# Moving layer 1's modulation row and the gMLP gate into the projection stage of a two-layer transformer kernel

## What was changed

`front` handles only layer 0's 12 blocks, and goes on to turn 24 for the spectrum. Layer 1's 12 blocks are loaded in `project` by GpSimd's queue into a ring of two; VectorE multiplies and adds the eight slices of a block into one total, TensorE sums the total over partitions by a product with ones, VectorE adds the bias, and GpSimd's queue stores the row. The products run in the order v, g, u, q, k, tiles are transposed one ahead of the v products, and the gate's statistics, small products and gating move from `mix` into `project`; the transposes of the gate stay in `mix`, with two banks.

```diff
+PROJECT_ORDER = (2, 4, 3, 0, 1)
-ALL_MOD_BLOCKS = 2 * MOD_BLOCKS
+LAST_TURN = 24
 def front(nc, m, a):
-    turns = range(ALL_MOD_BLOCKS + 1)
+    turns = range(LAST_TURN + 1)
...
-            for b in range(4, ALL_MOD_BLOCKS + 2):
+            for b in range(4, MOD_BLOCKS + 2):
...
-            if b < ALL_MOD_BLOCKS:
+            if b < MOD_BLOCKS:
                 pe.wait_ge(m.front_landed[b % FRONT_RING], 16 * (b // FRONT_RING + 1))
...
 def project(nc, m, a):
-    products = [(0, "q", f) for f in range(4)] + [(1, part, f) for f in range(4) for part in ("k", "kc")]
-    products += [(2, "v", t) for t in range(TT + CT)] + [(3, "u", t) for t in range(TT)] + [(4, "g", t) for t in range(TT)]
+    first_row_after = 7
+    products = [(0, "v", t) for t in range(TT + CT)]
+    products += [(1, "g", t) for t in range(TT)] + [(2, "u", t) for t in range(TT)]
+    products += [(3, "q", f) for f in range(4)] + [(4, part, f) for f in range(4) for part in ("k", "kc")]
...
+        @block.gpsimd
+        def _(pool):
+            for b in range(MOD_BLOCKS + 1):
+                if b < MOD_BLOCKS:
+                    if b >= 2:
+                        pool.wait_ge(m.mod_total_ready, b - 1)
+                    pool.dma_start(mod_ring[:, b % 2], modulation_block(a, 1, b)).then_inc(m.mod_block_landed[b % 2], 16)
+                if b >= 1:
+                    if b == 1:
+                        pool.dma_start(bias[:], a["mod_b"][1:2, 0:HALF]).then_inc(m.mod_bias1_landed, 16)
+                    pool.wait_ge(m.mod_row1_ready, b)
+                    pool.dma_start(m.mod_saved[:, (b - 1) * HALF:b * HALF], row[:]).then_inc(m.mod_row1_stored, 16)
+                    if b < MOD_BLOCKS:
+                        pool.dma_start(bias[:], a["mod_b"][1:2, b * HALF:(b + 1) * HALF]).then_inc(m.mod_bias1_landed, 16)
+            pool.wait_ge(m.mod_row1_stored, 16 * MOD_BLOCKS)
...
         def _(dve):
             modulate_rows_vector(m, dve, h, TT + CT)
+            def add_block(b):
+                dve.wait_ge(m.mod_block_landed[b % 2], 16 * (b // 2 + 1))
+                if b >= 2:
+                    dve.wait_ge(m.mod_total_summed, b - 1)
+                out = total[:, b % 2, :]
+                for k in range(KT):
+                    w = mod_ring[:, b % 2, k, :]
+                    if k == 0:
+                        last = dve.tensor_scalar(out, w, m.cond_own[:, 0:1], None, ALU.mult)
+                    else:
+                        last = dve.scalar_tensor_tensor(out, w, m.cond_own[:, k:k + 1], out, ALU.mult, ALU.add)
+                    if k < KT - 1:
+                        m.vector.link(dve, last)
+                last.then_inc(m.mod_total_ready, 1)
+            def finish_row(b):
+                dve.wait_ge(m.mod_bias1_landed, 16 * (b + 1))
+                dve.wait_ge(m.mod_total_summed, b + 1)
+                if b >= 1:
+                    dve.wait_ge(m.mod_row1_stored, 16 * b)
+                is_scale = b * HALF // D in (1, 4)
+                dve.scalar_tensor_tensor(row[:], m.psum[0:1, row_bank, :], 1.0 if is_scale else 0.0, bias[:], ALU.add, ALU.add).then_inc(m.mod_row1_ready, 1)
...
+            dve.wait_ge(m.rows_transposed, m.turned_before + 2 * (TT + 1))
+            for b in range(MOD_BLOCKS + 1):
+                if b < MOD_BLOCKS:
+                    add_block(b)
+                if b >= 1:
+                    finish_row(b - 1)
+                if b == 7:
+                    gate_moments()
+                if b == 9:
+                    normalise_gate()
...
+            for t in range(TT):
+                gate(t)
         def _(pe):
-            for t in range(TT + CT):
-                pe.wait_ge(m.rows_ready, m.rows_before + t + 1)
-                transpose_tile_tensor(m, pe, h[:, t % 2, :], t)
-            pe.wait_ge(m.columns_ready, m.turned_before + 2 * (TT + CT))
+            turn(0)
             for i, (n, what, j) in enumerate(products):
+                if what == "v":
+                    if j + 1 < TT + CT:
+                        turn(j + 1)
+                    pe.wait_ge(m.columns_ready, m.turned_before + 2 * (j + 1))
...
                 mm.then_inc(m.proj_ready, 1)
+                b = i - first_row_after
+                if 0 <= b < MOD_BLOCKS:
+                    pe.wait_ge(m.mod_total_ready, b + 1)
+                    if b >= 1:
+                        pe.wait_ge(m.mod_row1_ready, b)
+                    pe.matmul(m.psum[0:1, row_bank, :], m.ones[:, 0:1], total[:, b % 2, :], start=True, stop=True).then_inc(m.mod_total_summed, 1)
+                if i in (18, 20, 22, 24):
+                    mix_groups((18, 20, 22, 24).index(i))
...
 def mix(nc, m, a):
             bias_scores(0)
-            gate(0)
             bias_scores(1)
-            gate(1)
+            invert_sum(0)
             bias_scores(2)
-            invert_sum(0)
-            gate(2)
-            gate(3)
...
             scores(pe, 0)
-            pe.wait_ge(m.mix_consts_landed, 48)
-            mix_groups(pe, 0)
-            mix_groups(pe, 1)
-            turn_groups(pe, 0)
+            for t in range(TT):
+                turn_groups(pe, t)
             scores(pe, 2)
-            mix_groups(pe, 2)
-            turn_groups(pe, 1)
-            mix_groups(pe, 3)
-            turn_groups(pe, 2)
-            turn_groups(pe, 3)
```

More of the change, by code:

```diff
@@ L166, with modulation_block @@
 SPECTRUM_UNITS = 16
-def modulation_block(a, b):
-    return a["mod_w"][b // MOD_BLOCKS, b % MOD_BLOCKS]
+def modulation_block(a, layer, b):
+    return a["mod_w"][layer, b]
 def modulation_rows(b):
-    if b < MOD_BLOCKS:
-        return [(b + min(b, MOD_CTX_BLOCKS) + who, who) for who in range(2 if b < MOD_CTX_BLOCKS else 1)]
-    return [(b + MOD_CTX_BLOCKS, 0)]
+    return [(b + min(b, MOD_CTX_BLOCKS) + who, who) for who in range(2 if b < MOD_CTX_BLOCKS else 1)]
 def front(nc, m, a):
-    turns = range(ALL_MOD_BLOCKS + 1)
+    turns = range(LAST_TURN + 1)
     with ExitStack() as scope:
@@ L209, in load_weights @@
         def load_weights(sp, b):
-            sp.dma_start(ring[b % FRONT_RING], modulation_block(a, b)).then_inc(m.front_landed[b % FRONT_RING], 16)
+            sp.dma_start(ring[b % FRONT_RING], modulation_block(a, 0, b)).then_inc(m.front_landed[b % FRONT_RING], 16)
         def load_bias(sp, b):
[L213 to L218, removed]
+            source = a["mod_b"][0:1, b * HALF:(b + 1) * HALF]
+            sp.dma_start(bias[:, b % 2, :], source.to_broadcast([P, HALF])).then_inc(m.mod_bias_landed[b % 2], 16)
         @block.sync
@@ L237, in _ @@
                 sp.dma_start(decay[:, t, :], a["decay"][t * P:(t + 1) * P, :]).then_inc(m.decay_landed[t], 16)
-            for b in range(4, ALL_MOD_BLOCKS + 2):
+            for b in range(4, MOD_BLOCKS + 2):
                 for group_ready in m.mod_group_ready:
                     sp.wait_ge(group_ready, b - FRONT_RING + 1)
-                if b < ALL_MOD_BLOCKS:
+                if b < MOD_BLOCKS:
                     load_weights(sp, b)
                 else:
[L245 to L249, removed]
+                    n = b - MOD_BLOCKS
+                    load_block(m, sp, PROJECT_FIRST + n, a["ab_w_in"][PROJECT_ORDER[n]])
+                sp.wait_ge(m.mod_row_taken, modulation_rows(b - 4)[-1][0] + 1)
+                load_bias(sp, b - 2)
                 if b == 4:
@@ L257, in _ @@
                     sp.dma_start(decay[:, t % 2, :], a["decay"][t * P:(t + 1) * P, :]).then_inc(m.decay_landed[t % 2], 16)
[L258 to L268, removed]
+            sp.dma_start(m.ident[:], a["ident"]).then_inc(m.setup_landed, 16)
+            sp.dma_start(m.ranks[:], a["ranks"]).then_inc(m.setup_landed, 16)
+            sp.wait_ge(m.filter_ready, 4 * TT)
+            for t in range(1, TT):
+                sp.dma_start(m.x[:, t, :], a["x"][0, t * P:(t + 1) * P, :]).then_inc(m.setup_landed, 16)
+            sp.wait_ge(m.highest_stored, 32)
+            sp.dma_start(m.x[:, 0, :], a["x"][0, 0:P, :]).then_inc(m.setup_landed, 16)
         def modulation_tensor(pe, b):
-            if b < ALL_MOD_BLOCKS:
+            if b < MOD_BLOCKS:
                 pe.wait_ge(m.front_landed[b % FRONT_RING], 16 * (b // FRONT_RING + 1))
@@ L284, in modulation_broadcast @@
         def modulation_broadcast(pe, b):
-            if b >= 1:
+            if 1 <= b <= MOD_BLOCKS:
                 pe.wait_ge(m.mod_parts_taken, b)
@@ L360, in modulation_vector @@
         def modulation_vector(dve, n):
-            if n < ALL_MOD_BLOCKS:
+            if n < MOD_BLOCKS:
                 for group_ready in m.mod_group_ready:
@@ L366, in modulation_row_vector @@
         def modulation_row_vector(dve, n):
-            if n >= 1:
+            if 1 <= n <= MOD_BLOCKS:
                 b = n - 1
-                is_scale = (b % MOD_BLOCKS) * HALF // D in (1, 4)
-                cols = slice(b % MOD_BLOCKS * HALF, (b % MOD_BLOCKS + 1) * HALF)
+                is_scale = b * HALF // D in (1, 4)
```

(133 more changed lines are left out.)

22 lines of the change are left out of this document (2 added, 20 removed).

## The program it belongs to

```python
mod = (silu(c) @ mod_w[i] + mod_b[i])            # both layers, 1 x 6144, from 24 MB of weights each
h, h_ctx = modulate(x, sh1, sc1), modulate(ctx, csh1, csc1)   # 512 and 256 rows
# layer 0
p = h @ w_in                                     # columns: q, k, v, u, gv, 512 each
u, gv = gelu(p[..., u_cols]), gelu(p[..., gv_cols])
k_ctx, v_ctx = h_ctx @ w_in[:, k_and_v_cols]
a = neighbourhood_attention(q, k, v, k_ctx, v_ctx, rpb)
mixed = einsum('gpq,bnqgc->bnpgc', w_s, normalize(gv)) + b_s   # per 128-token chunk, 4 groups
y = concat([a, u * mixed]) @ w_out
```

## Baseline

| what | value |
|---|---|
| time, median of 3 runs | 3585.91 us (3581.87 to 3593.31) |
| time of the profiled execution | 3582.96 us |
| its span | 3580.9 us |
| TensorE busy | 3014.5 us (84%) |
| VectorE busy | 2233.9 us (62%) |
| ScalarE busy | 1038.2 us (29%) |
| GpSimd busy | 1313.4 us (37%) |
| DMA | 1227.96 MB, mean 343 GB/s |

### Its profile

The page is one execution under the profiler, slowest core; times in us unless marked ns, Lnnn a source line. Parts: engine busy times, 40 slices in busy tenths (PEclk is TensorE's granted clock), DMA queues, the critical chain, the costliest instruction groups (busy, mean ns, idle before and its releaser), DMA issues. The chain is left out here.

```text
span 3580.9 us, 30190 instructions
## 1 busy us (share of the span) xinstructions
PE 3014.5 (84%) x7748; PEld 1312.2 (37%) x7748; DVE 2233.9 (62%) x5028; ACT 1038.2 (29%) x3111; POOL 1313.4 (37%) x1112
## 2 busy tenths in 40 slices
PE   7999899899997777777778989889998787778776
PEld 2344454344442232232223444334443232223222
DVE  4320568666666777676664366766666676667667
ACT  1011442233333333333331000333333333333332
POOL 0000323444444445544540000444444444554553
PEclk9999999999999999999999999899999999999999
DMA  8921217999999999999994112999999999999997
GB/s 341 381 87 51 88 71 296 421 421 421 418 421 420 416 393 422 422 410 422 422 422 172 71 59 94 388 421 421 422 416 421 416 399 422 422 422 412 422 422 329
DMA packets 173014, 1227.96 MB, mean 343 GB/s; under 512 B 20082, under 2 KB 22131, under 8 KB 32174
## 3 DMA queue, kind: packets, MB, share of 16 engines
q0 software_dynamic: 147456, 1073.81, 72.5%
q1 hardware_dynamic: 23122, 148.69, 10.8%
q10 hardware_dynamic: 2332, 4.22, 0.3%
HBM read 1220.32 MB, written 6.32 MB: 343 GB/s over the span
## 5 line engine op out<-in xcount | busy, mean ns | idle before, releaser
L1438 PE MATMUL psum<-weight_ring,ctx_cols 128*128 128x512 f32 x2048 | 960.6, 613 | 248.5 <-ACT ctx_cols L1314 248.3
L1181 DVE CUSTOM_DVE_ANT_0 weight_ring<-weight_ring,xm_rows 128x1024 f32<-128x1024 f32 x512 | 624.6, 1225 | 357.9 <-DMA weight_ring<-in_peer_uv,current 319.9
L1138 POOL DMA_INDIRECT weight_ring<-in_peer_uv,current x480 | 581.0, 1210 | 656.8 <-PE psum L1438 588.2
L1438 PEld LDWEIGHTS psum<-weight_ring,ctx_cols 128*128 128x128 f32 x2048 | 377.8, 193 | 795.6 <-ACT ctx_cols L1314 404.2
L1438 PE MATMUL psum<-mod_rows,ctx_cols 128*128 128x512 f32 x1024 | 508.8, 621 | 112.1 <-ACT ctx_cols L1314 112.1
L1306 ACT ACTIVATE dots<-dots 128x2 f32<-128x2 f32 x512 | 104.1, 203 | 1696.6 <-DVE dots L1181 1696.6
L1438 PE MATMUL psum<-rows_ring,ctx_cols 128*128 128x512 f32 x1024 | 497.9, 609 | 99.4 <-ACT ctx_cols L1314 99.3
L1181 DVE CUSTOM_DVE_ANT_0 rows_ring<-rows_ring,xm_rows 128x1024 f32<-128x1024 f32 x256 | 314.0, 1226 | 222.9 <-DMA rows_ring<-in_peer_uv,current 197.2
L1181 DVE CUSTOM_DVE_ANT_0 mod_rows<-mod_rows,xm_rows 128x1024 f32<-128x1024 f32 x256 | 313.9, 1226 | 212.9 <-DMA mod_rows<-in_peer_uv,current 196.8
L1138 POOL DMA_INDIRECT mod_rows<-in_peer_uv,current x240 | 292.2, 1218 | 324.4 <-PE psum L1438 285.9
L1138 POOL DMA_INDIRECT rows_ring<-in_peer_uv,current x240 | 286.4, 1193 | 288.2 <-PE psum L1438 255.1
(11 more groups left out here) (243 smaller groups left out, 2802.2 us busy)
## 6 DMA issues: line engine op xcount, KB each, us to landing
wq<-in_peer_wq SPq DMA_DIRECT2D x32, 1024.0 KB, 9.1
weight_ring<-in_mod_w SPq DMA_DIRECT2D x12, 2048.0 KB, 11.8
front_ring<-in_mod_w SPq DMA_DIRECT2D x12, 2048.0 KB, 12.0
weight_ring<-in_hy_w_in SPq DMA_DIRECT2D x6, 2048.0 KB, 7.5
weight_ring<-in_ab_w_in SPq DMA_DIRECT2D x5, 2048.0 KB, 7.5
weight_ring<-in_peer_uv,current POOLq DMA_INDIRECT x480, 12.3
spectrum_saved<-ctx_cols ACTq DMA_DIRECT2D x16, 256.0 KB, 8.0
weight_ring<-in_ab_w_out SPq DMA_DIRECT2D x2, 2048.0 KB, 8.1
```

The lines of the kernel that those rows point to most:

```text
L1138: pool.indirect_dma_start(out=ring[slot], out_offset=None, in_=table, in_offset=bass.IndirectOffsetOnAxis(ap=index, axis=0)).then_inc(m.ro ...
L1181: dve.tensor_tensor_reduce(out=u, in0=u, in1=m.xm[:, t, :], scale=1.0, scalar=0.0, op0=ALU.mult, op1=ALU.add, accum_out=dots[:, n % RING:n ...
L1438: mm = pe.matmul(m.psum[:, 2 * (t % 2) + half, :], diagonal[:, slot, :], v_part[slot][:, half * HALF:(half + 1) * HALF], start=False, stop ...
```

## Forecast, written ahead of the run

The prediction took serial load, addition and row rounds of some 16 us to bound the projection, against TensorE's 7 us a product. Terms -32 + 92 - 6 = +54, taken as +47, gave 3633 us, range 3606 to 3660.

## Measured

The edit cost 1.4% of the run time.

The changed kernel takes 3635.45 us (median of 4 runs, 3629.35 to 3640.84) against 3586.4 us: a ratio of 1.0142, 95% interval 1.0124 to 1.0159. It is 49 us slower.

The account below looks back on a forecast made before the run.

Parts of the forecast that it names:

- the ring of two overlaps nothing: Projection: GpSimd's load of block b+1 waits for row b-1, which VectorE finishes only after adding block b.
- a round of load, addition, row and issues: Projection: load 7.5 us, additions 5.6 with links, sum and row about 1.2, issues about 2; some 16 us.
- The front: Layer 1's modulation leaves twelve turns, about 2.6 us each; projection begins near 166 us instead of 198.87: 32 us won.
- The projection: TensorE waits for rows after each of twelve products; 277 us instead of 185, 92 more, net of the 3 won.
- The gain at the start: Projection: beginning after two tiles instead of six wins some 3 us, as other transposes go between products.
- The first row: Projection: layer 1's first modulation row is done about 75 us after the projection begins.
- the rest behind the last sum: End of the projection: some 42 us of products and gate work follow the last sum, at 235 us.
- The attention: Mixing stage: first scores wait for table load and 2.1 us mask as before; gate work behind goes, estimated 6 us.
- The forecast's terms: Whole kernel: -32 front, +92 projection, -6 gate work in the mixing stage give +54; +47 taken for smaller issue costs.

## Review

### Why the prediction was right, and where it was not

**Main cause, as forecast.** The forecast was that the ring of two overlaps nothing, because GpSimd's load of the next block stands behind its wait for a row that VectorE finishes only after adding the block before; that a round of load, addition, row and issues takes 16 us; and that TensorE, which needs 7 us for a product, waits through ten of them. The trace has rounds of 15.9 us, VectorE idle for 88 us before ten landings, and a projection of 270.7 us instead of 185.4. With the load issued ahead of that wait and nothing else changed, VectorE's wait for loads fell to 12 us, rounds took 8.8 us and the kernel 3569.39 us: 66 us less than the change, and 17 us less than before. With seven eighths of the additions left out, rounds fell by 4.9 us, so load and addition do stand in series. The serial load is what makes the change slower; the order of the products and the gate in the projection, without the moved row, gain (3577.01 us, 0.9977 of before).

**The front: 32 us forecast, 40.9 measured.** The forecast took a spectrum unit at its busy time of 3.70 us, out of the 6.32 us of a turn. Without layer 1's modulation units follow each other 3.43 us apart, as the next matmuls start before the last have ended, so twelve turns give 12 x (6.32 - 3.43) = 35 us. From the first spectrum unit to the first modulation of a tile the kernel before took 99.8 us and the changed kernel 64.35, which is 35.5 us less; every further run took one or the other, by the front that it had. The other 5.4 us lie ahead of the first unit and are no part of the change: it began at 99.05 us before and at 93.66 after, and between 93.7 and 101.3 us over all seven profiles. TensorE's clock differs there. From 50 to 60 us the granted clock was 0.50 of full speed in the execution of before, the level of 1.2 GHz, and 1.00, 2.4 GHz, in that of after; the same two groups of eight matmuls took 7.19 and 6.37 us in the one, and 3.96 and 3.70 us in the other. In the one of before TensorE had stood idle for 3.35 us until 48.72, waiting for a block, before the clock fell at 50 us, and it rose near 63.6 us, after 15 us of matmuls without a gap.

**The projection: +92 us forecast, +85.3 measured.** The gain at the start was sized too low: the first product began 6.7 us after the first modulation instead of 16.8, and the four transposes put between products took 0.9 us each, so 6.6 us were won there and not 3. The first row was done 69 us after the projection began; the forecast said 75, though its own terms (16.8 us less the 3 won, eight products of 7 us, 1.2 us for sum and row) add up to 71. The rounds (16 us forecast, 15.9 measured) and the rest behind the last sum (42 forecast, 42.5 measured) had the right length. Inside the round misses cancelled: in one of 15.65 us, the load took 7.8 us (7.5 forecast), the additions 5.9 (5.6), the row 0.7 (1.2 with the sum, which was ready long before and is no part of the round), and the way to the next load's issue 1.3 (2, as GpSimd's issues took 0.5 us each and not 1.2). The forecast had an addition at half of the 1.23 us of a tile twice as wide; it took 752 ns.

**The attention: -6 us forecast, -6.8 measured.** As forecast, the mask of the first table sets its start, and only the gate's work behind it is gone: VectorE takes the first masked scores 12.3 us after the stage's start in both kernels, and the first transposes follow 12.9 us later before and 6.2 us later after.

**Missed: the stages behind.** The forecast had them unchanged; in the profiles they took 9 us more. With the 32 bytes of the conditioning tile put into the kernel before and nothing else, it took 3592.77 us, 1.0021 of before (1.001 to 1.0032): 6.4 us come from the moved tiles alone. In all five profiles with these 32 bytes the stretch behind the attention's first transposes took 3180.4 to 3189.5 us, against 3171.4 in that of before. The gathers' 131,072 packets of 8 KB lasted 316.3 ns on average in the changed kernel and 315.6 in the kernel before; over 16 DMA engines that makes an estimated 8192 x 0.7 ns = 6 us. Executions of one kernel spread by some 12 us, so the remaining 3 are not told apart from that. With 64 bytes instead of 32 the changed kernel took 3597.01 us and the packets 311.5 ns, by which the same estimate gives 39 us, of 38 measured. So 38 of the 49 us were also won back by moving tiles alone, with the serial loads in place and the attention beginning at the same time: the two are separate prices.

**The sum.** The forecast's terms gave +54, lowered to +47 for cheaper issues; the measured +49 is -40.9 + 85.3 - 6.8 + 9.0 = +46.6 in the profiles, to within their spread. That the total came out close owes something to misses that cancel: more won in the front and up to the first row, and more lost behind.

### What to carry to other kernels

A ring of two overlaps transfers only if the issuing engine's own stream lets the next load go out while the block before is in use: read that stream for waits on results of the current block, and put the loads ahead of them. Count a round in series as load, use, hand-over and issue, and compare it with the pace of the engine that waits. When a change adds a small tile ahead of large ones, time the kernel before with that tile alone, and compare how long the gathers' packets last, since the shift can cost or win nearly as much as the change.

### What the runs showed of the hardware that was not expected

Where the gathers' targets lie in the on-chip memory changes the rate of the gathers. With everything behind one tile moved by 32 bytes the kernel before took 1.0021 of its time; with a shift of 64 bytes instead of 32 the changed kernel fell from 3635.45 to 3597.01 us, the rate in the gathers' slices rising from some 420 to 427 GB/s. The share of the gathers' 8 KB packets that lasted 309 ns was 20% in the kernel before and with 32 bytes, and 98.7% with 64; the rest mostly took 311 to 321 ns. In the built programs the two rings that moved start 192, 224 and 0 bytes past a multiple of 256 in these three cases. A quarter of the gathers go to the tile of the modulation rows, which did not move and starts 128 bytes past such a multiple; as 98.7% of all packets were short in the last case, its packets were short too. So of the four places 0 and 128 were fast, and 192 and 224 slower; over all packets the mean fell from 315.6 and 316.3 to 311.5 ns.

The Trainium skill, "DMA: Bandwidth & Descriptors", How a descriptor splits into AXI transactions, says that a transfer that does not start at a multiple of 256 bytes begins with a transaction from the multiple below it, whose bytes ahead of the start are fetched unused and still cost time. The rings that became fast do start at such a multiple, but the tile at 128 bytes past one was as fast, so as a rule for a gather's target this case does not bear it out, and the mechanism stays open.

On VectorE the time of an instruction does not halve with its columns: an addition or multiplication of two 128x1024 float32 tiles in on-chip memory took 1.23 us, one of 128x512 tiles 691 ns, and not 615. A multiply-and-add of two 128x512 tiles with one scalar per partition took 752 ns, in the moved row and, in the kernel before already, in the long convolution.

GpSimd's issue of a plain 2 MB load took 0.56 us, and that of a 2 KB store 0.49 us, against the mean of 1.21 us of its gathers.
